# Last loads four places behind, the variance of the final layer norm partly on ScalarE, and the encoder memory loaded by SyncE

### Which function is being tuned?

```python
x = layer_norm(DN_ALPHA * x + merged @ w_mix_out, ln1_g, ln1_b)
q = heads(x @ w_q); k = heads(mem @ w_k); v = heads(mem @ w_v)
probs = softmax(q @ k.T * XHEAD_DIM ** -0.5)
x = layer_norm(DN_ALPHA * x + (probs @ v) @ w_xo, ln2_g, ln2_b)
ffn = (gelu(causal_dwconv(x @ w_ffn_gate) + b) * (x @ w_ffn_up)) @ w_ffn_down
x = layer_norm(DN_ALPHA * x + ffn, ln3_g, ln3_b)

def layer_norm(x, g, b):            # mean and variance over 1024 channels
    mu = mean(x); var = mean((x - mu) ** 2)
    return (x - mu) * rsqrt(var + 1e-5) * g + b
```

### What does the change do?

The memory load becomes an entry of SyncE's list, between the pair that begins with tile 86 and the one that begins with tile 88, and counts as one place of the list. The loads of tiles 181, 182 and 183 wait for the load four places ahead of them, not three. In the last layer norm the second product and its matrix go; ScalarE squares a half's mean minus the average mean, and takes the root of that square plus the average variance, to which VectorE has added epsilon when it copied both from PSUM.

```diff
+MEM_AFTER = 88
 AHEAD = 3
+LATE_AHEAD = 4
-LOADS = SINGLES + [("pair", t) for t in range(N_SINGLE, LATE, 2)] + [("w", t) for t in range(LATE, N_ALL - 1)] + ...
+LOADS = SINGLES + [("pair", t) for t in range(N_SINGLE, MEM_AFTER, 2)] + [("mem", 0)]
+LOADS += [("pair", t) for t in range(MEM_AFTER, LATE, 2)] + [("w", t) for t in range(LATE, N_ALL - 1)] + ...
...
             for at, (kind, t) in enumerate(LOADS):
                 if at >= WINDOW_FROM:
-                    sp.wait_ge(*landed(*LOADS[at - AHEAD]))
+                    sp.wait_ge(*landed(*LOADS[at - (LATE_AHEAD if t > LATE else AHEAD)]))
...
+                elif kind == "mem":
+                    sp.wait_ge(merged_ready, len(MERGED))
+                    sp.dma_start(mem_t[:, :, :], memt).then_inc(memt_loaded, 16)
...
-            mm(ps[:, B_STAT, 0:2], pair_mean[:, :], mv[:, :], start=True, stop=True)
-            mm(ps[:, B_STAT, 2:3], pair_diff[:, :], mv[:, 0:1], start=True, stop=True).then_inc(both_done, 1)
+            mm(ps[:, B_STAT, 0:2], pair_mean[:, :], mv[:, :], start=True, stop=True).then_inc(both_done, 1)
...
-            act.wait_ge(merged_ready, len(MERGED))
-            act.dma_start(mem_t[:, :, :], memt).then_inc(memt_loaded, 16)
...
             fn(scrap[:, :], ident[:, 0:1], ACT.Sqrt)
-            act.wait_ge(var_ready, 1)
-            fn(std[:, 0:1], var[:, :], ACT.Sqrt, bias=eps[:, :]).then_inc(std_ready, 1)
+            act.wait_ge(both_ready, 1)
+            fn(gap[:, :], both[:, 0:1], ACT.Square, scale=-1.0, bias=mv[:, 0:1]).then_inc(gap_ready, 1)
+            act.wait_ge(gap_ready, 1)
+            fn(std[:, :], gap[:, :], ACT.Sqrt, bias=both[:, 1:2]).then_inc(std_ready, 1)
...
             dve.wait_ge(both_done, 1)
-            v.tensor_copy(both[:, :], ps[:, B_STAT, 0:3]).then_inc(both_ready, 1)
+            v.tensor_tensor(both[:, :], ps[:, B_STAT, 0:2], eps_row[:, 0:2], ALU.add).then_inc(both_ready, 1)
             dve.wait_ge(both_ready, 1)
-            v.scalar_tensor_tensor(var[:, :], both[:, 2:3], both[:, 2:3], both[:, 1:2], ALU.mult, ALU.add).then_inc(var_ready, 1)
```

More of the change, by code:

```diff
@@ L128 @@
 LATE = N_ALL - 4
+MEM_AFTER = 88
 AHEAD = 3
-LOADS = SINGLES + [("pair", t) for t in range(N_SINGLE, LATE, 2)] + [("w", t) for t in range(LATE, N_ALL - 1)] + [("last", N_ALL - 1)]
+LATE_AHEAD = 4
+LOADS = SINGLES + [("pair", t) for t in range(N_SINGLE, MEM_AFTER, 2)] + [("mem", 0)]
+LOADS += [("pair", t) for t in range(MEM_AFTER, LATE, 2)] + [("w", t) for t in range(LATE, N_ALL - 1)] + [("last", N_ALL - 1)]
 WINDOW_FROM = len(SINGLES) + AHEAD
@@ L154, in slots @@
     for kind, t in LOADS[len(SINGLES):]:
+        if kind == "mem":
+            continue
         if t >= LATE and (t - LATE) % 2:
@@ L239, in build @@
         part = sb("part", [P, 2, 2, N66])
-        eps = sb("eps", [P, 1])
+        eps_row = sb("eps_row", [P, 2])
         scrap = sb("scrap", [P, 1])
@@ L247, in build @@
         pair_mean = sb("pair_mean", [P, P])
-        pair_diff = sb("pair_diff", [P, P])
         scaled_ident = sb("scaled_ident", [P, P])
@@ L325, in build @@
             mv = t3("mv", [P, 2])
-            both = t3("both", [P, 3])
-            var = t3("var", [P, 1])
-            std = t3("std", [P, 2])
+            both = t3("both", [P, 2])
+            gap = t3("gap", [P, 1])
+            std = t3("std", [P, 1])
+            istd = t3("istd", [P, 1])
         ps = ctx.enter_context(nc.psum_tensor("ps", [P, 8, 512], F32))
@@ L450, in build @@
         both_ready = sem("both_ready")
-        var_ready = sem("var_ready")
+        gap_ready = sem("gap_ready")
         std_ready = sem("std_ready")
@@ L564, in landed @@
             def landed(kind, t):
+                if kind == "mem":
+                    return memt_loaded, 16
                 if kind == "pair":
@@ L1195, in _ @@
             v.memset(ones_k[:, :], 1.0 / P)
-            v.memset(eps[:, :], EPS)
+            v.memset(eps_row[:, 0:1], 0.0)
+            v.memset(eps_row[:, 1:2], EPS)
             v.memset(one_row[:, :], 1.0).then_inc(one_ready, 1)
@@ L1317, in _ @@
                         v.tensor_tensor(pair_mean[:, t], ident[:, 0:OWN], ident[:, OWN:P], ALU.add)
-                        v.tensor_tensor(pair_diff[:, t], ident[:, 0:OWN], ident[:, OWN:P], ALU.subtract)
                 if c == 3:
-                    for m in (pair_mean, pair_diff):
-                        v.tensor_scalar(m[:, :], m[:, :], 0.5, None, ALU.mult)
+                    v.tensor_scalar(pair_mean[:, :], pair_mean[:, :], 0.5, None, ALU.mult)
                 if 0 < c < KC - 1:
@@ L1497, in _ @@
             dve.wait_ge(std_ready, 1)
-            v.reciprocal(std[:, 1:2], std[:, 0:1]).then_inc(istd_ready, 1)
+            v.reciprocal(istd[:, :], std[:, :]).then_inc(istd_ready, 1)
             dve.wait_ge(istd_ready, 1)
@@ L1502, in _ @@
                 dve.wait_ge(gain_steps, i + 1)
-                v.scalar_tensor_tensor(y[:, cols], y[:, cols], std[:, 1:2], ln_shift[:, cols], ALU.mult, ALU.add).then_inc(y_ready, 1)
+                v.scalar_tensor_tensor(y[:, cols], y[:, cols], istd[:, :], ln_shift[:, cols], ALU.mult, ALU.add).then_inc(y_ready, 1)
         @block.gpsimd
```

### What did one profiled run look like?

How to read it: one execution, slowest core, us unless ns; L and a number is a source line. 1 busy time by engine, 2 the same in 40 slices (tenths; PEclk the granted TensorE clock), 3 DMA queues, 4 the chain that set the end, 5 groups by cost and what they waited for, 6 DMA issues and landing times.

```text
span 318.7 us, 10176 instructions; the slowest of 8 cores (315.9 to 318.7 us)
## 1 busy us (share of the span) xinstructions
PE 293.1 (92%) x4592; PEld 244.0 (77%) x4592; DVE 143.3 (45%) x304; ACT 130.4 (41%) x242; POOL 12.7 (4%) x42
## 2 busy tenths in 40 slices
PE   8799999999999979899998998999999999967583
PEld 8479888888888868899998897999864766735151
DVE  2667376979879677712661353004422112110204
ACT  3634776876868577301261243021434213210320
POOL 0044000000000000000300000001100000000000
PEclk9999999999999999999999999999999999999999
DMA  6999999999999999999999999999999999999981
GB/s 188 302 341 327 340 334 307 322 336 335 344 336 338 336 337 343 335 336 295 343 341 330 327 349 325 348 336 335 326 334 336 338 338 331 309 309 322 336 277 40
DMA packets 16606, 101.70 MB, mean 319 GB/s; under 512 B 1842, under 2 KB 2226, under 8 KB 6067
## 3 DMA queue, kind: packets, MB, share of 16 engines
q1 hardware_dynamic: 16272, 99.87, 94.6%
q10 hardware_dynamic: 292, 1.19, 1.3%
HBM read 100.79 MB, written 0.26 MB: 317 GB/s over the span
## 4 chain that ended last, share of the span: by engine, by line
DMA 88%; SPq 9%; DVE 1%; issue 1%; PE 1%; DVEq 0%
DMA ring<-in_stream 66%; DMA more<-in_stream 12%; DMA over_mem<-in_stream 9%; SPq L557 7%; DMA more<-in_single 2%; SPq L562 1%; SPq L554 1%; PE ps L894 0%; DVE stats L1485 0%; DVE dev L1503 0%; DVE dev L1495 0%; SPq L576 0%; DVEq L223 0%; PE ps L934 0%; PE ps L935 0%
## 5 line engine op out<-in xcount | busy, mean ns | idle before, releaser
L600 PEld LDWEIGHTS ps<-xw,ring 128*64 128x64 f32 x1536 | 46.8, 137 | 7.2 <-issue 7.0
L600 PE MATMUL ps<-xw,ring 128*64 128x68 f32 x1536 | 49.0, 224 | 2.0 <-issue 1.9
L600 PE MATMUL ps<-act,ring 128*64 128x68 f32 x1344 | 46.8, 225 | 2.0 <-issue 1.0
L600 PEld LDWEIGHTS ps<-act,ring 128*64 128x64 f32 x1344 | 42.8, 137 | 6.0 <-issue 3.9
L620 PE MATMUL ps<-x_hi,lw_hi 128*128 128x512 f32 x64 | 25.8, 404 | 2.0 <-DVE lw_lo L1202 2.0
L621 PE MATMUL ps<-x_lo,lw_hi 128*128 128x512 f32 x64 | 25.0, 391 | 0.0
L622 PE MATMUL ps<-x_hi,lw_lo 128*128 128x512 f32 x64 | 24.9, 389 | 0.0
L606 PE MATMUL ps<-act,ring 128*128 128x68 f32 x192 | 24.0, 278 | 0.0
L606 PEld LDWEIGHTS ps<-act,ring 128*128 128x128 f32 x192 | 22.3, 191 | 0.9
L1234 DVE SCALAR_TENSOR_TENSOR u<-ps,par,u 128x511 f32<-128x511 f32 (+2 forms) x24 | 17.9, 747 | 1.9 <-ACT u L1013 1.3
L1140 ACT ACTIVATE gs<-ps 128x264 f32<-128x264 f32 (+1 forms) x6 | 2.2, 372 | 37.7 <-PE ps L600 37.7
(11 more groups left out here) (227 smaller groups left out, 495.2 us busy)
## 6 DMA issues: line engine op xcount, KB each, us to landing
ring<-in_stream SPq DMA_DIRECT2D x61, 1024.0 KB, 9.4
more<-in_stream SPq DMA_DIRECT2D x10, 1024.0 KB, 9.3
over_mem<-in_stream SPq DMA_DIRECT2D x10, 1024.0 KB, 9.5
ring<-in_single SPq DMA_DIRECT2D x18, 512.0 KB, 18.4
ring<-in_xt SPq DMA_DIRECT2D x3, 512.0 KB, 8.0
more<-in_single SPq DMA_DIRECT2D x3, 512.0 KB, 6.1
ring<-in_gates SPq DMA_DIRECT2D x2, 512.0 KB, 17.9
mem_t<-in_memt ACTq DMA_DIRECT2D x1, 1024.0 KB, 13.3
```

What stands on the lines that cost most here:

```text
L600: ins = mm(o[c:c + COLS], w[:, c:c + COLS], rhs, start=first, stop=last)
```

### How fast was the old version?

| | |
|---|---|
| median of 3 runs | 319.74 us |
| profiled execution: time, span of its slowest core (core 1) | 320.5 us, 318.7 us |
| spans of the 8 cores | 315.9 to 318.7 us |
| busy: PE, DVE, ACT | 92%, 45%, 41% of the span |
| moved by the DMA engines | 101.70 MB, mean 319 GB/s |
| chain that ended last | DMA 88%, SPq 9%, DVE 1%, issue 1%, PE 1% |
| the memory load: issued, time to landing, first read by ScalarE | 145.05 us, 13.3 us, 162.62 us |
| stream loads issued by SyncE near it | 141.97, 146.60, 151.52, 156.77 us |
| the two halves of the last tile: issue begins, median time to landing | 306.95 us, 4.7 us |
| TensorE's last product with them ends | 312.85 us |
| first store of the output issued | 316.10 us |

### Did it help?

The kernel needs nearly the same time, 0.34% less.

Over 15 runs of each kernel the changed one takes 318.97 us in the median (318.14 at the lowest), the one before 320.18 us; the ratio is 0.9966, 95% interval 0.9949 to 0.9982.

What follows compares the result with a forecast made beforehand. The prediction took the stream of weights to bound the kernel to its end. Its terms, 0.6 + 0.4 + 0.2 = 1.2 us, gave 318.5 us, with a range of 317.4 to 319.7 us.

Steps and rivals of the forecast that it cites:

- What bounds the kernel: Whole kernel, to its end: the stream of weights bounds it (last chain 88% DMA), so savings there show in full.
- The hole in the transfers: End of the weight stream, 306 to 308 us: one more load in flight closes the 174 GB/s hole, 0.6 us.
- The last layer norm: Behind the last product: copy starts some 0.25 us sooner, variance step's 0.14 us leaves VectorE; 0.4 us in sum.
- The memory's load: Memory load moved to SyncE: rate around its old issue was 279 GB/s against 344 later; counted as 0.2 us.
- The chance that the branches hold SyncE: SyncE, held at the memory load by a late core's branches, starts following pairs 1.5 us later: 320.4 us; slower chance 0.05.

### Why was the prediction nearly right, and where it was not?

The main cause of the gain is the shorter end of every core: 0.4 us from last loads that leave earlier and 0.36 us from a shorter last layer norm, as read in the traces. With these two parts alone, and the memory's load back on ScalarE, the mean span of four cores with a mean granted clock of 0.97 fell from 317.11 to 316.26 us; with the whole change it was 316.31 us. The forecast was 1.2 us less, at 318.5 us. In the comparison the kernel took 1.1 us less (ratio 0.9966), at 318.97 us. That the two savings lie so close is partly luck, as one term of the forecast sum, 0.2 us, stands for a gain that no run shows. The time is off by more, since the forecast started from 319.74 us and the kernel before took 320.18 us in the comparison.

- **What bounds the kernel.** The forecast said that the stream of weights binds to the end, so that what is saved there shows in full. That held: the chain of waits is 88% DMA in both kernels, and with the last three waits moved the other way, from three places back to two, the end stretch (from the issue of the pair of tiles 178 and 179 to the last product's end) took 18.81 us, 2.3 to 2.5 us more than in the three kernels with three places (16.35, 16.39 and 16.55 us), and the total grew by 2.7 us. For a gain it held less surely, as the open ends below tell.
- **The hole in the transfers, forecast at 0.6 us.** The forecast took it that one more load in flight sends the halves of the last tile out earlier and closes a hole in the stream. The mechanism was right. From 306 to 308 us the rate was 174 GB/s on the slowest core before and 332 on that of the changed kernel, and the end stretch fell from 16.35 to 15.94 us, mean of the eight cores; with the waits alone changed, on a second chip, it was 15.90 us, against 16.39 and 16.55 us in two kernels of that chip with the waits left alone. So the term measured 0.4 us in the two first profiles and 0.5 to 0.65 us on the second chip; the forecast had read it from one hole on one core, the slowest, and these profiles don't tell 0.4 from 0.6 us.
- **The last layer norm, forecast at 0.4 us.** The forecast was that the copy starts sooner and the variance step leaves VectorE, while ScalarE's square and root fit beside the two gain steps. From the aggregation to the first store every core took 2.73 us before and 2.37 to 2.38 us after, so 0.36 us. Of that, 0.22 us lie between the product's start and the copy's (0.64 to 0.42 us), for want of the second product, and 0.14 us between the copy and the gain steps (0.34 to 0.20 us), for want of the variance step. That the gain steps and not the root decide when the reciprocal starts was right as well: the square and the root end at 312.91 us, the gain steps at 313.18. No table load came between them.
- **The memory's load, forecast at 0.2 us.** This step failed. It took a stretch of 279 GB/s around the load's issue as partly the doing of a load issued by ScalarE. The runs showed a load that costs the same from either engine. On a chip whose stream ran at 330 to 333 GB/s, three kernels with the load on ScalarE held 330 to 331 GB/s from 140 to 160 us, and one with it on SyncE 330. On another chip the rate dipped from 337 to 326 GB/s with ScalarE and to 325 GB/s with SyncE. Only the place of the dip differed a little: from 143 to 147 us the eight cores moved 305 GB/s with ScalarE and 319 with SyncE. In mean span SyncE's load was 0.17 us slower on the first of these chips and 0.05 us slower on the other, with errors of 0.19 and 0.16 us. The pair of tiles 178 and 179, near the end of the stream, left at 294.73 us with ScalarE and 294.74 us with SyncE, mean of eight cores. The 330 GB/s of the changed kernel's profile against 322 before, which looks like the proof, was not seen again. The Trainium skill, "DMA: Bandwidth & Descriptors", section "Issuing engines are not separate DMA queues", states that transfers share the same 16 engines and interleave whichever engine starts them. The traces agree with that rule, with 326 and 325 GB/s.
- **The chance that the branches hold SyncE.** The forecast took it that the branches are ready before SyncE reaches the memory's load, and named the contrary as the strongest way to a slower kernel. In the changed kernel's profile it was right on all eight cores: on core 0 the load waited 2.5 us for a weight load ahead of it, left at 150.83 us in place of the forecast 148, and landed 9.4 us later, ahead of its reader at 163.4 us. In the profile of the same kernel on another chip it was wrong on four cores, which waited 0.2 to 3.2 us for the branches. The price that the forecast feared, a total of 320.4 us from a stream that never makes the delay up, didn't show: in that execution the core held for 3.2 us took 317.1 us, and a core of the same die that wasn't held 317.3 us.

What stays open: on the chip with the slower stream, the waits alone and the norm alone moved the mean span by -0.09 and -0.16 us, with errors of about 0.2 us, where their ends were shorter by 0.45 and 0.36 us in the traces, and neither moved the time (ratios 1.0009 and 1.0010, with half-widths of 0.002). The gain expected of each, taken off the time, lies just outside its interval. So it is shown that the two ends together shorten the kernel on one chip, and not that each does so alone. Whether on such a chip a quicker end is partly paid back by the pace of the stream was not tried. Why that pair left 0.62 us earlier in the changed kernel's first profile than before (294.42 against 295.04 us) is not known either. Nor is the last 0.3 us between 0.8 us of mean span and 1.1 us of time explained; the interval of 0.6 to 1.6 us covers it, and the slowest of the four cores with the higher clock fell by 1.0 us.

### What carries over to other kernels?

A window of loads that is deep enough in whole units may be too shallow once the units are halved: where the last loads are smaller, count bytes in flight and not loads. A rate that dips beside a suspect in one profile is no evidence against it until kernels with the suspect elsewhere are seen not to dip. Here six more profiles undid what two had shown. And where a part saves a third of a microsecond, read it from its own stretch on all cores, as the time of the slowest of eight cores can't resolve it.

### What did the runs show of the hardware?

- **Bytes in flight set the rate at the end of the stream.** Just after the last tile's issue at most 1.0 MB (its two halves and one single load) were in flight with waits two places back, 1.5 MB with three and 2.0 MB with four. From 2 us before that issue to 4 us after, the eight cores moved 233 GB/s in the mean with two places, 252 to 266 GB/s with three (three kernels) and 308 to 322 GB/s with four (four kernels). Two places back, on core 3, the rate over the last 6 us was 203 to 221 GB/s and a half of the last tile landed in 3.9 us; three back, on core 1, the halves landed in 4.7 us and the rate had one hole of 174 GB/s; four back it held 332 to 367 GB/s on core 0 of the changed kernel until the last bytes left. The steady stream has 3 MB in flight and 9.4 us to land, which comes to its rate: three loads of 1024 KB, or 3.15 million bytes, in 9.4 us are 335 GB/s, and it ran at 334 GB/s in the first profiles.
- **A lower clock on one die takes the end out of the stream's hands.** TensorE of core 2, in the profile of the changed kernel on the chip whose two dies differed, was busy without a pause when its granted clock fell from 0.92 (240 to 245 us) to 0.81 of the upper of its two levels, 2.4 GHz (250 to 255 us), and was 0.81 again in every stretch from 260 to 308 us. These are its stretches then and at the end:

```profile
240.00:245.00 5.00, 5.00 (x129) 4.85 (x130) 1.90 (x5) 1.94 (x6) 0.00 (x0) 0.92 1.00 339
...
250.00:255.00 5.00, 5.00 (x36) 3.04 (x34) 0.42 (x1) 0.87 (x2) 0.00 (x0) 0.81 1.02 347
...
308.00:312.00 4.00, 4.00 (x35) 2.88 (x36) 0.42 (x1) 1.36 (x2) 0.00 (x0) 0.91 0.04 13
```

  From 308 us on its loads had all but landed (13 GB/s), and TensorE still worked until 316.1 us: there the end stretch was 22.2 us against 14.8 to 16.6 us on cores 4 to 7. That last loads that leave earlier have nothing to give on such a core follows from this and was not tried. The Trainium skill, "TensorE: Matmul & The Clock Gate", section "Seeing it yourself", states that a peak-current limit can take the whole die to 13/16 (81.2%) of the clock while the load lasts; the trace agrees: all four cores of the die show 0.81 from 280 to 290 us, and core 5 of the other die 1.00.
- **The same stream has not the same pace on every chip.** From 160 to 260 us it ran at 334 GB/s in the first profiles and on the chip whose two dies differed, and at 328 to 329 GB/s on the chip of the runs with one part each; the kernel before took 319.74 us on the first and 324.56 us on the latter.
